# The middle tap of a short convolution, moved from TensorE to VectorE

### What does this kernel compute?

```
def conv3(x, w):                       # zero padding at both ends of a sequence
    xp = jnp.pad(x, pad)
    return w[0] * xp[..., :-2, :] + w[1] * xp[..., 1:-1, :] + w[2] * xp[..., 2:, :]

def odd_mixer(h, w_in, conv_w, w_out, rows):
    bg, cg, hv = jnp.split(h @ w_in, 3, axis=-1)
    xc = cg * hv
    yc = conv3(xc, conv_w)             # context: sequences of 256; latents: grid rows of 64
    return (bg * yc) @ w_out
```

### Which lines change?

The middle tap's matmul is taken out of the chain; the first side tap now opens the bank. VectorE then adds the middle tap in place: bank = xc * (the tap's weight per channel) + bank, for both groups, and after that does the combine as before. dg shrinks from 24 to 16 used matrices, so that VectorE builds two a step where it built three.

```diff
@@ conv(m), TensorE
                 claim(b)
-                pe.matmul(PS[b][:, 0:b_ - a], dg[:, 8 + m, :], xc[:, r, a:b_], start=True, stop=False)
                 for s in range(nseg):
                     o0 = s * n
-                    pe.matmul(PS[b][:, o0 + 1:o0 + n], dg[:, m, :], xc[:, r, a + o0:a + o0 + n - 1], start=False, stop=False)
-                    inst = pe.matmul(PS[b][:, o0:o0 + n - 1], dg[:, 16 + m, :], xc[:, r, a + o0 + 1:a + o0 + n], start=False,
-                                     stop=(s == nseg - 1))
+                    pe.matmul(PS[b][:, o0 + 1:o0 + n], dg[:, m, :], xc[:, r, a + o0:a + o0 + n - 1], start=(s == 0), stop=False,
+                              skip_group_check=True)
+                    inst = pe.matmul(PS[b][:, o0:o0 + n - 1], dg[:, 8 + m, :], xc[:, r, a + o0 + 1:a + o0 + n], start=False,
+                                     stop=(s == nseg - 1), skip_group_check=True)
@@ resid, n == 2, VectorE
-                    for j in range(3 * mg, 3 * mg + 3):
-                        dve.tensor_scalar(dg[:, j, :], ident[:, :], vecBT[:, 56 + j:57 + j], None, OP.mult).then_inc(*ve.up("dg"))
+                    for j in range(2 * mg, 2 * mg + 2):
+                        tap = 56 + j if j < 8 else 64 + j
+                        dve.tensor_scalar(dg[:, j, :], ident[:, :], vecBT[:, tap:tap + 1], None, OP.mult).then_inc(*ve.up("dg"))
@@ mixed(m), VectorE
             for gi in (1, 0):
                 a, b_, c = GRPS[gi]
+                ps = PS[pbank[("conv", m)] + gi][:, 0:b_ - a]
                 dve.wait_ge(*mm.at("conv", m, gi))
+                dve.scalar_tensor_tensor(ps, xc[:, m % 2, a:b_], vecBT[:, 64 + m:65 + m], ps, OP.mult, OP.add).then_inc(*ve.up("conv", m, gi))
+            for gi in (1, 0):
+                a, b_, c = GRPS[gi]
+                ps = PS[pbank[("conv", m)] + gi][:, 0:b_ - a]
+                dve.wait_ge(*ve.at("conv", m, gi))
                 dve.wait_ge(*ve.at("bg", m, gi))
-                dve.scalar_tensor_tensor(mix1T[:, m, a:b_], tb[:, m % 2, a:b_], wbias[1][:, 3 * m + 2, c:c + 1],
-                                         PS[pbank[("conv", m)] + gi][:, 0:b_ - a], OP.add, OP.mult).then_inc(*ve.up("mix1", m, gi))
+                dve.scalar_tensor_tensor(mix1T[:, m, a:b_], tb[:, m % 2, a:b_], wbias[1][:, 3 * m + 2, c:c + 1], ps, OP.add, OP.mult
+                                         ).then_inc(*ve.up("mix1", m, gi))
```

### What did one profiled run look like?

How to read it: one execution, slowest core, us unless ns; L and a number is a source line. 1 busy time by engine, 2 the same in 40 slices (tenths; PEclk the granted TensorE clock), 3 DMA queues, 4 the chain that set the end, 5 groups by cost and what they waited for, 6 DMA issues and landing times.

```text
span 683.0 us, 12462 instructions; the slowest of 8 cores (677.8 to 683.0 us)
## 1 busy us (share of the span) xinstructions
PE 643.1 (94%) x4367; PEld 384.4 (56%) x4367; DVE 365.2 (53%) x814; ACT 302.5 (44%) x517; POOL 44.3 (6%) x87
## 2 busy tenths in 40 slices
PE   0698999989999999999999999999999999999994
PEld 0245645446666656566565656666556565444584
DVE  0273544565484556666997125656557666411134
ACT  0845745547533478777121213111369777410111
POOL 1000000200010000000100000010000000000000
PEclk9899999999999999999999999999999999999998
DMA  8999997652679999895899999899784668550013
GB/s 225 148 163 209 220 205 125 87 115 94 118 113 167 166 173 170 147 153 110 131 169 168 171 171 171 141 162 168 119 147 77 123 107 142 97 89 1 1 47 138
DMA packets 17931, 93.03 MB, mean 136 GB/s; under 512 B 2384, under 2 KB 5840, under 8 KB 8144
## 3 DMA queue, kind: packets, MB, share of 16 engines
q0 software_dynamic: 11088, 78.78, 70.3%
q1 hardware_dynamic: 6784, 13.48, 6.2%
HBM read 165.78 MB, written 5.24 MB: 250 GB/s over the span
## 4 chain that ended last, share of the span: by engine, by line
PE 87%; DMA 7%; DVE 2%; ACT 2%; issue 2%; SPq 0%; POOL 0%; DVEq 0%; ACTq 0%; POOLq 0%
PE ps L680 53%; PE ps L359 17%; PE ps L883 12%; DMA ring<-l_w_mod 5%; DMA xT<-xin 2%; DVE gtmp L1454 1%; ACT sqo L997 1%; DVE xT L1580 0%; PE ps L439 0%; PE ps L377 0%; PE ps L809 0%; PE ps L808 0%; PE ps L523 0%; PE ps L521 0%; PE ps L805 0%
## 5 line engine op out<-in xcount | busy, mean ns | idle before, releaser
L680 PE MATMUL ps<-hT,ring 128*128 128x512 bf16 (+1 forms) x1408 | 232.8, 326 | 0.3 <-DVE wbias L1527 0.3
L680 PEld LDWEIGHTS ps<-hT,ring 128*128 128x128 bf16 x1408 | 137.4, 98 | 88.8 <-issue 0.5
L1529 DVE TENSOR_TENSOR tq<-ps,rstd 128x256 f32<-128x256 f32 (+1 forms) x160 | 87.8, 555 | 66.2 <-ACT aT L1167 39.1
L1164 ACT ACTIVATE rl<-tq,wbias 128x256 f32<-128x256 f32 (+1 forms) x128 | 76.4, 607 | 27.2 <-DVE tq L1529 26.1
L883 PE MATMUL ps<-aT,ring 128*128 128x512 bf16 (+1 forms) x512 | 83.8, 326 | 1.1 <-DVE tq L1529 1.1
L680 PE MATMUL ps<-aT,ring 128*128 128x512 bf16 (+1 forms) x512 | 84.2, 326 | 0.0
L1234 DVE SCALAR_TENSOR_TENSOR prod<-ring,scB 128x1024 bf16<-128x1024 bf16 x64 | 76.0, 1217 | 0.0
L883 PEld LDWEIGHTS ps<-aT,ring 128*128 128x128 bf16 x512 | 50.0, 98 | 34.9 <-issue 1.6
L1152 ACT ACTIVATE hT<-xT,Amod 128x256 bf16<-128x256 f32 (+1 forms) x48 | 26.8, 606 | 94.8 <-DVE xT L1492 94.8
L680 PEld LDWEIGHTS ps<-aT,ring 128*128 128x128 bf16 x512 | 49.9, 98 | 32.3
L1167 ACT ACTIVATE aT<-rl 128x768 bf16<-128x768 f32 x64 | 54.1, 845 | 5.9
(11 more groups left out here) (144 smaller groups left out, 661.7 us busy)
## 6 DMA issues: line engine op xcount, KB each, us to landing
ring<-l_ffn_w POOLq DMA_DIRECT2D x32, 1024.0 KB, 15.4
ring<-l_w_mod POOLq DMA_DIRECT2D x24, 1024.0 KB, 17.3
ring<-l_w_in POOLq DMA_DIRECT2D x14, 1024.0 KB, 20.8
xT<-xin SPq DMA_DIRECT2D x4, 768.0 KB, 10.7
xo<-xoth SPq DMA_DIRECT2D x3, 1024.0 KB, 23.3
ring<-l_w_out POOLq DMA_DIRECT2D x4, 768.0 KB, 12.8
ns<-Sfp SPq DMA_DIRECT2D x8, 256.0 KB, 2.2
ring<-l_w_out POOLq DMA_DIRECT2D x2, 1024.0 KB, 15.2
```

What stands on the lines that cost most here:

```text
L680: inst = pe.matmul(PS[b][:, 0:width], w[:, k, m * 128:(m + 1) * 128], rhs(k), start=(first and k == ks[0]), stop=(last and k == ks[-1]))
L1164: act.activation(rl[:, m % 2, a:b_], tq[m % 3][:, a:b_], AF.Relu, bias=wbias[2 * l][:, m, c:c + 1]).then_inc(*ac.up("relu", l, m, gi))
L1529: dve.tensor_tensor(out[:, a:b_], PS[b][:, 0:b_ - a], rstd[:, a:b_], OP.mult).then_inc(*ve.up(*sig, gi))
```

### How long did it take before?

| what | value |
|---|---|
| time, median of 3 runs | 682.3 us (682.1 to 683.25) |
| the profiled execution's own time | 684.0 us |
| its span on the slowest core (core 5) | 683.0 us |
| TensorE busy over the span | 643.1 us (94%) |
| VectorE busy over the span | 365.2 us (53%) |
| chain that ended last, share of TensorE | 87% |
| 450 to 460 us: TensorE busy | 10.00 us of 10 |
| 450 to 460 us: VectorE busy | 6.25 us of 10 |
| 450 to 460 us: ScalarE busy | 1.23 us of 10 |
| granted TensorE clock, 420 to 480 us | 1.00 of full |

### Did it help?

The edit hardly moved the run time (-0.32%).

The changed kernel takes 680.71 us (median of 7 runs, 680.25 to 681.18), the kernel before, run beside it, 682.74 us. The ratio is 0.9968, with a 95% interval of 0.9957 to 0.9980: about 2.2 us less, with an interval of 1.4 to 2.9 us (the two medians lie 2.03 us apart). One of the seven runs of the kernel before, 802.58 us, fell in the chip's slow state and is left out of the ratio. The profiled execution took 680.44 us.

What follows compares the result with a forecast made beforehand. TensorE was taken to set the time in the eight rounds. From 682.3 us, 2.6 us of removed matmuls leave and a 0.3 us last-round stall is added: 680.0 us, 8 times in 10 between 678.8 and 681.9.

Steps and rivals of the forecast that it cites:

- What sets the time: In the eight rounds TensorE is busy without a gap, so TensorE time removed there should leave the end.
- The size of the gain: The middle tap's two matmuls leave each round: 0.11 and 0.22 us, 0.33 together, 2.6 us in eight rounds.
- VectorE's additions: Two added VectorE operations a round, 0.48 and 0.75 us, were expected to cause no new TensorE wait inside the rounds.
- The price of 1.23 us a round: VectorE's two added operations in each round, priced by the present combine on the same shapes: 0.48 and 0.75 us.
- the 128x512 eviction of the next projection: In each round, this VectorE operation after the additions was to start 0.2 to 0.4 us late against TensorE.
- The last round: After the last convolution, TensorE's last four of 18 matmuls wait for VectorE's combined rows: a stall of 0.2 to 0.3 us.
- The strongest way to a slower kernel: Additions cost twice the combine, holding banks back 0.5 us a round, 4 us against 2.6 won: 683.7 us; slower 0.07.

### Why was the prediction right?

**What sets the time: right.** The prediction said that TensorE alone sets the time in the eight rounds, and that time taken from it there leaves the end. From the first convolution to the end of the eighth TensorE took 65.61 us before and 63.01 us after, on each of the eight cores to 0.01 us; the 18.95 us behind that, up to the next norm's statistics, and the 170.98 us from there to the last statistics did not change. The main cause of the 2.2 us measured is these 2.60 us.

**The size of the gain: right.** The middle tap was priced by the distance of starts, 0.11 us for 256 columns and 0.22 us for 512, and not by the 0.27 and 0.38 us that the profile gives as the lengths of these matmuls. Eight times 0.33 is 2.6, and the trace has 2.60. By the lengths it would have been 5.2 us, twice the truth. The Trainium skill, in "VectorE: DVE Perf Modes", the section "The TRN2 errata", gives a matmul max(60, 6 + columns) cycles at 2.4 GHz; an estimate by that page is 262 + 518 cycles, 0.325 us a round and 2.6 us in eight, and the trace agrees.

**VectorE's additions: free, as forecast, and with more room than forecast.** With the additions left out of the changed kernel altogether, so that the middle tap was not computed, the rounds took the same 63.01 us. With the additions put in beside TensorE's middle tap they took 65.61 us, the same as without. This tells that the whole 2.60 us are TensorE's columns, and none is spent on VectorE's side. The price of 1.23 us a round was a little high: the pair takes 1.05 us from one group's start to the next one's (446.37 to 447.42 us), because the second operation starts before the first has ended. The prediction also expected the 128x512 eviction of the next projection to start 0.2 to 0.4 us late for this; it starts about 2.95 us after that projection's first matmul, where it was 2.94 before, so nothing was late.

**The last round: wrong, by 0.2 to 0.3 us.** The prediction added VectorE's four operations up to 2.46 us after the last convolution and had TensorE wait 0.2 to 0.3 us for the last combined rows. In the trace the four take 2.23 us (481.18 to 483.41), and TensorE's matmul that needs the result starts at 483.62, when it was due: no wait. The failed step is that durations of neighbouring VectorE operations were added although they overlap, here by 0.23 us in all. This row of the kernel before, two combines of a round that take 1.15 us together against 0.48 + 0.75, would have shown it:

```profile
448.68 1.15 DVE L1550 SCALAR_TENSOR_TENSOR mix1T<-tb,wbias,ps 128x256 bf16<-128x256 f32 x2
```

A smaller part is the start: VectorE began 0.17 us before the first of the 18 output-projection matmuls that cover it (481.18 against 481.35), where the prediction's times put it 0.08 us before it. The place was right: with the tap added twice, TensorE waits 0.82 us there, its only new wait, and the stretch behind the last convolution grows by 0.98 us. One more pass of 1.05 us thus cost 0.98, so the changed kernel got by with about 0.07 us to spare.

**The strongest way to a slower kernel: excluded.** It was that the operations on the bank cost twice the combine and hold banks back in each round. They cost about the same (749 ns on average for the 512 columns, against 740 for the combine). Even three times the additions, with VectorE busy 57.41 of 60 us, made no round longer, although the 128x512 eviction then starts about 4.9 us after its projection's first matmul in place of 2.94. That kernel took 683.78 us, but all it lost came behind the last convolution.

**The time.** 680.0 us was forecast, 2.3 us less than before; 2.2 us less was measured, with an interval of 1.4 to 2.9. That 2.3 lies nearer to 2.2 than the 2.60 of the rounds do is luck: the wait of 0.3 us that makes the difference did not exist. What stays open are the last tenths: the kernel without the additions had a ratio of 0.9954 (0.9940 to 0.9967) against 0.9968 (0.9957 to 0.9980), and the one with both 1.0009 (0.9999 to 1.0019). From the first convolution to the last statistics nothing answers to that, and before it the cores' own scatter is several microseconds. Behind the last statistics the one profiled execution of the kernel with both takes 8.1 to 8.9 us, where the kernels before and after take 7.7 to 8.1; whether that comes from the kernel or from that execution is not shown. Nor is it shown what the 16 diagonal matrices in place of 24, built ahead of the first convolution, are worth: no kernel changed them alone.

### What carries over to other kernels?

Price a matmul that leaves a full TensorE by the distance between the starts of its neighbours, not by its listed length, and expect the gain to last only if the engine that takes the work over has that room in each round. Look for the end of the loop: inside the rounds VectorE could be filled from 39 to 57 of 60 us for nothing, while behind the last round, where TensorE had about 0.07 us to spare, one more addition of 1.05 us already cost 0.98 us. And when VectorE operations follow each other without a wait, take the distance of starts for them too.

### What did the runs show of the hardware?

- With the middle tap added three times, a wait of TensorE of 2.04 us was followed on core 5 by a granted clock of 0.50 of full, that is 1.2 instead of 2.4 GHz, and this cost 1.37 us more; on core 3 the same wait was followed by full clock. Seven of the eight cores show the fall (0.81 on average over 483 to 492 us). With the tap added twice, a wait of 0.82 us was followed by full clock on all eight (1.00 over 482 to 492 us). So a gap can cost more than its length, and not on every core. The Trainium skill says in "TensorE: Matmul & The Clock Gate", Part 1, "What's actually happening", that throttled is the default state and activity releases it. Core 5 agrees as to the release: TensorE was busy 2.00 us of 2 at 0.50, and the clock came back to 1.00; why core 3 was spared no run here shows.
- VectorE operations that read and write one PSUM bank in place took about as long as ones that read it and write SBUF: 479 and 749 ns for 256 and 512 columns, against 473 and 740.
- With three additions, VectorE at 57.41 of 60 us busy still delayed no TensorE instruction inside the rounds. My expectation for that kernel had put VectorE's work at 9.6 us a round, above TensorE's 8.9, and so forecast 4 to 5 us lost in the rounds; none were lost.
